# Stick-breaking attention: two query blocks per output bank and per copy, two output banks, four score buffers, four staging rows

**Trace summary.** How to read it: one execution, slowest core, us unless ns; L and a number is a source line. 1 busy time by engine, 2 the same in 40 slices (tenths; PEclk the granted TensorE clock), 3 DMA queues, 4 the chain that set the end, 5 groups by cost and what they waited for, 6 DMA issues and landing times. The chain is left out here.

```text
span 2915.0 us, 43748 instructions
## 1 busy us (share of the span) xinstructions
PE 2725.5 (93%) x14835; PEld 2233.3 (77%) x14835; DVE 1845.9 (63%) x2853; ACT 1370.3 (47%) x2508; POOL 925.3 (32%) x839
## 2 busy tenths in 40 slices
PE   6999977879999989996999899999999899999998
PEld 5888864757777767875888688887888787878787
DVE  5343438868889875546666755666556758484853
ACT  4222224758888873414444555565555424242421
POOL 0010100746667641210000122333322434444442
PEclk9999988989999999997999999999999999999999
DMA  5433345273323224333323343334544465656554
GB/s 174 108 81 92 83 133 75 59 198 90 76 63 77 59 79 131 101 126 112 102 86 109 108 145 110 111 112 141 173 140 137 116 154 109 159 103 171 101 113 86
DMA packets 291144, 328.23 MB, mean 113 GB/s; under 512 B 113816, under 2 KB 220320, under 8 KB 290720
## 3 DMA queue, kind: packets, MB, share of 16 engines
q1 hardware_dynamic: 276704, 291.96, 33.6%
q0 software_dynamic: 13824, 33.56, 7.8%
q10 hardware_dynamic: 464, 0.79, 0.1%
HBM read 206.57 MB, written 126.88 MB: 114 GB/s over the span
## 5 line engine op out<-in xcount | busy, mean ns | idle before, releaser
L3252 PE MATMUL f_ps_bank<-f_big,h_wv 128*128 128x512 f32 x1280 | 503.2, 393 | 28.5 <-DVE f_big L3098 19.1
L3253 PE MATMUL f_ps_bank<-f_big,h_wv 128*128 128x512 f32 x1280 | 500.6, 391 | 0.0
L3254 PE MATMUL f_ps_bank<-f_big,h_wv 128*128 128x512 f32 x1280 | 500.1, 391 | 0.0
L736 POOL TENSOR_TENSOR a_w<-a_on,a_left 128x512 f32<-128x512 f32 (+3 forms) x320 | 304.4, 956 | 154.8 <-DVE a_left L784 136.1
L2995 ACT ACTIVATE h_wv<-h_w_sum 128x512 fp32r<-128x512 f32 x252 | 159.0, 631 | 351.5 <-PE f_ps_bank L3254 349.2
L2938 POOL TENSOR_TENSOR h_w_sum<-h_w_raw 128x512 f32<-128x512 f32 x63 | 90.9, 1443 | 731.3 <-DMA h_w_raw<-in_w_up 453.2
L3252 PEld LDWEIGHTS f_ps_bank<-f_big,h_wv 128*128 128x128 f32 x1280 | 241.6, 189 | 86.2 <-issue 30.4
L3254 PEld LDWEIGHTS f_ps_bank<-f_big,h_wv 128*128 128x128 f32 x1280 | 241.8, 189 | 50.6
L3253 PEld LDWEIGHTS f_ps_bank<-f_big,h_wv 128*128 128x128 f32 x1280 | 241.9, 189 | 49.4
L3094 DVE TENSOR_TENSOR h_wv<-h_w_raw,h_wv 128x512 fp32r<-128x512 f32 x189 | 170.9, 905 | 155.8 <-ACT h_wv L2995 151.7
L2995 ACT ACTIVATE h_wv<-h_w_raw 128x512 fp32r<-128x512 f32 x189 | 118.9, 630 | 195.7 <-PE f_ps_bank L3254 180.0
(11 more groups left out here) (401 smaller groups left out, 6119.6 us busy)
## 6 DMA issues: line engine op xcount, KB each, us to landing
h_w_raw<-in_w_up SPq DMA_DIRECT2D x32, 1024.0 KB, 6.7
a<-h_xr SPq DMA_DIRECT2D x128, 256.0 KB, 3.4
h_w_raw<-a SPq DMA_DIRECT2D x32, 1024.0 KB, 5.2
h_raw<-in_w_down SPq DMA_DIRECT2D x32, 512.0 KB, 6.6
out<-h_xr POOLq DMA_DIRECT2D x64, 256.0 KB, 4.5
out<-h_xr POOLq DMA_DIRECT2D x32, 512.0 KB, 5.6
p_xt<-in_x SPq DMA_DIRECT2D x16, 512.0 KB, 4.8
q<-p_raw SPq DMA_DIRECT2D x64, 128.0 KB, 2.5
```

Source lines behind the costliest of these rows:

```text
L736: pool.tensor_tensor(w[m % WS][:, 0:k1 - k0], on[m % ONS][:, 0:k1 - k0], left[a][i % 2][:, at + k0 + 1:at + k1 + 1], ALU.mult).then_inc(we ...
L3252: pe.matmul(o, wv(i, 0)[:, k, :], hv(i, 0)[:, k, :], start=(k == 0), stop=False)
L3253: pe.matmul(o, wv(i, 0)[:, k, :], hv(i, 1)[:, k, :], start=False, stop=False)
L3254: mm = pe.matmul(o, wv(i, 1)[:, k, :], hv(i, 0)[:, k, :], start=False, stop=(k == KH - 1))
```

**Starting point.**

| what | value |
| --- | --- |
| time, median of 3 | 2918.43 us (2918.28 to 2919.48) |
| the profiled execution's own time | 2917.92 us |
| its span, the page's measure | 2915.0 us |
| granted TensorE clock, mean | 0.973 |
| TensorE busy (PE), whole span | 2725.5 us, 93% |
| VectorE busy (DVE), whole span | 1845.9 us, 63% |
| first to last TensorE product of the attention | 608.3 to 1063.7 us |
| outputs copied by VectorE (L805) | 64, median 292 ns |

**Computes.**

```python
def block(args):                      # one block of 128 queries
    qi, i = args
    logits = jnp.einsum('bqhd,bkhd->bhqk', qi, k, preferred_element_type=jnp.float32) * scale
    mask = key_pos[None, :] < q_pos[:, None]
    log_beta = jax.nn.log_sigmoid(logits)
    log_1m_beta = jnp.where(mask, jax.nn.log_sigmoid(-logits), 0.0)
    after = lax.cumsum(log_1m_beta, axis=3, reverse=True) - log_1m_beta
    w = jnp.where(mask, jnp.exp(log_beta + after), 0.0)
    return jnp.einsum('bhqk,bkhd->bqhd', w.astype(v.dtype), v)
```

**Patch.** Two blocks of queries, even and odd, now share one bank of outputs, side by side, and there are two such banks, used by turns. VectorE copies both blocks at once (256 columns, 32 copies in place of 64), with a lag of 11 slots in place of 9. A bank's first product waits for the copy of the pair before the last. The eighth bank of the accumulator memory comes from the scores, which have four buffers in place of five; the lead of the scores stays 4. There are four staging rows in place of two, each with its own semaphore.

```diff
-    ZS, ONS, WS, WTS = 5, 6, 6, 8
-    LEAD, TURN_LAG, ACT_LAG, DVE_LAG, GATHER_LAG, Y_LAG = 4, 3, 7, 5, 7, 9
+    ZS, ONS, WS, WTS = 4, 6, 6, 8
+    LEAD, TURN_LAG, ACT_LAG, DVE_LAG, GATHER_LAG, Y_LAG = 4, 3, 7, 5, 7, 11
...
-        yt = sb("yt", [P, 2, BANK])
+        yt = sb("yt", [P, 4, BANK])
...
-        y_ps = ctx.enter_context(nc.psum_tensor("a_ps_y", [P, BANK], F32))
+        y_ps = [ctx.enter_context(nc.psum_tensor(f"a_ps_y{b}", [P, BANK], F32)) for b in range(2)]
...
-        y_stored = [sem(f"y_stored{h}") for h in range(2)]
+        y_stored = [sem(f"y_stored{part}") for part in range(4)]
...
-                    wait(sp, y_copied, s * BLOCKS + (part + 1) * 4)
-                    sp.dma_start(yt_dram[s * P:(s + 1) * P, part * BANK:(part + 1) * BANK], yt[:, part % 2, :]
-                                 ).then_inc(y_stored[part % 2], DMA)
+                    wait(sp, y_copied, (s * BLOCKS + (part + 1) * 4) // 2)
+                    sp.dma_start(yt_dram[s * P:(s + 1) * P, part * BANK:(part + 1) * BANK], yt[:, part, :]
+                                 ).then_inc(y_stored[part], DMA)
...
-                if last and a == 1:
-                    part = s * 4 + i // 4
+                if last and a == 1 and i % 2:
+                    part = i // 4
+                    two = slice((i % 4 - 1) * P, (i % 4 + 1) * P)
                     wait_gathered(dve, m + 1)
-                    wait(dve, y_stored[part % 2], part // 2 * DMA)
-                    dve.tensor_copy(yt[:, part % 2, i % 4 * P:(i % 4 + 1) * P], y_ps[:, 0:P]
-                                    ).then_inc(y_copied, 1)
+                    wait(dve, y_stored[part], s * DMA)
+                    dve.tensor_copy(yt[:, part, two], y_ps[i // 2 % 2][:, 0:2 * P]).then_inc(y_copied, 1)
...
-                    wait(pe, y_copied, blocks_of[m])
+                    if i % 2 == 0:
+                        wait(pe, y_copied, blocks_of[m] // 2 - 1)
...
-                        mm = pe.matmul(y_ps[a * HEAD:(a + 1) * HEAD, 0:P], v[a][(2 * s + half) % 3][:, cols],
+                        mm = pe.matmul(y_ps[i // 2 % 2][a * HEAD:(a + 1) * HEAD, i % 2 * P:(i % 2 + 1) * P], v[a][(2 * s + half) % 3][:, cols],
```

More of the change, by code:

```diff
@@ L711, in _ @@
                 else:
-                    sp.wait_ge(y_stored[0], (2 * s + 1) * DMA)
+                    sp.wait_ge(y_stored[0], STEPS * DMA)
                     ahead.load_ys(sp, yt_dram, ahead_loaded)
@@ L715, in _ @@
             sp.wait_ge(ahead_loaded, ahead.FIRST_LOADS * DMA)
-            for part in range(2):
-                sp.wait_ge(y_stored[part], 2 * STEPS * DMA)
+            for part in range(4):
+                sp.wait_ge(y_stored[part], STEPS * DMA)
         @block.gpsimd
```

**Outcome.** Slower: a run takes 0.56% more time than it did.

The kernel after takes 2935.42 us, the median of five runs (2930.85 to 2936.07), against 2918.32 us before; the ratio of the times is 1.0056, 95% interval 1.0044 to 1.0067. It is slower by 0.56%, some 16 us. The profiled execution took 2933.98 us, with a span of 2931.9 us (2915.0 before).

A forecast was written before the change was run, and what follows sets the result against it. TensorE, busy 443.4 of 456 us, was taken to set the attention's pace. From 2918.4 us, less 6 at the outputs, plus 12 at the scores, came 2924 us, with a range of 2910 to 2946.

The forecast's parts named there:

- a loss of 12 us at the scores: In the attention, scores wait for a scan one later than before; taken as 12 us, from 10 to 16 us.
- a gain of 6 us at the outputs: In the attention, two output banks and four staging rows remove waits at output copies; taken as 6 us, from 4 to 7.
- one stall of 0.15 to 0.25 us for each of the 64 query blocks, 10 to 16 us: Attention scores: TensorE stalls for a later scan, 0.15 to 0.25 us per query block, 10 to 16 us in all.
- I put the gain at 4 to 7 us: Attention outputs: removing TensorE's waits for the output copy, held by staging-row stores, was to win 4 to 7 us.
- the change can win only TensorE's 12.6 us of idle time: Attention: TensorE's work stays as it is, so only its 12.6 us idle, partly the stage's start, can be won.
- the 4.0 us that the prediction counted: Attention outputs: TensorE waited 4.0 us in two places for the output copy, itself held by a staging-row store.
- VectorE is not the limit, so this time counts only as slack: Attention outputs: VectorE's removed waits (27.0 and 8.7 us) and half its 64 copies' fixed part count only as slack.
- The strongest way to the other side: Attention: VectorE's 35.7 us of waits become lead, scans always in time, 7 us won, 2911 us; faster by over 0.2%: 0.23.
- the 35.7 us of waits at the outputs: Attention: VectorE's waits of 27.0 us for gathered outputs and 8.7 us for stores, which were to fall away.

**Why the prediction came out as it did.**

The prediction said 2924 us, slower, as a loss of 12 us at the scores and a gain of 6 us at the outputs; 2935.4 us were measured, 1.0056 times the time before. The side and both mechanisms hold; both terms were sized at about half of what the runs showed (27 and 11 us).

**The main cause: the score waits for the scan of its own iteration.** A slot is one head's piece of keys, and each iteration scans one. With five score buffers and scores made four slots ahead, a score waited for the scan of the iteration before; with four buffers it waits for the scan of its own. In the fixed order, VectorE makes this scan after a copy of turned weights (every third group) that waits for TensorE's turn of two iterations before. So TensorE waits for VectorE, which had waited for TensorE. In the whole attention the weight loads of scores waited 30.7 us for scans in 96 places, against 6.9 us in 39 places before. Shown by runs: four score buffers alone, in the kernel before, took 2978.8 us (ratio 1.0221). All five buffers kept and the scores made five slots ahead in place of four, which gives the same wait for the scan of the own iteration, took 2978.4 us (1.0211), the same. And the change itself with the scores three slots ahead and ScalarE's copies of turned weights one slot earlier, still with four buffers, took 2905.9 us (0.9965). In this last run the waits for scans were 6.2 us. So the lack of an iteration between scan and score is the cause, and not the number of buffers by itself.

**The loss was mis-sized: "one stall of 0.15 to 0.25 us for each of the 64 query blocks, 10 to 16 us".** The change lost 27 us against the kernel with five score buffers, paired copies and four staging rows on one output bank (1.0056 less 0.9963 is 0.93% of 2918 us), and as much against itself with the scores three slots ahead and ScalarE's copies one slot earlier (1.0056 less 0.9965). Either kernel differs from the change by more than the one hand-over, so this is near to its price and not exactly it. The traces before and after agree: scan by scan, the change falls behind by 5.7 to 7.9 us in each of the four steps, 28 us in all, and wins back some 4 us at each of the three boundaries between them. The failed term is the length of a stall more than their count. In the kernel after 64 waits for scans were over 0.22 us, against 2 before, and they took 24.9 us, 0.39 us each in place of 0.15 to 0.25 us. They don't come once for a block either: 41 of the 64 blocks had one to four. That stalls would be long could be read ahead: in the kernel before, 193 of the 320 scores began before the scan four slots back had ended. The loop is as tight as that: in a stall at 857 us of the kernel after, a copy of 0.56 us and a scan of 0.95 us stand between the turn's end at 855.79 us and the score at 857.30 us.

**The gain was mis-sized: "I put the gain at 4 to 7 us", since "the change can win only TensorE's 12.6 us of idle time".** Paired copies and four staging rows with five score buffers took 2904.0 us (0.9963), a gain of 0.37% or 11 us. The term left out is the clock. In the kernel before, at each of three boundaries between steps (pairs of heads), the output copy waited 2.7 to 3.1 us for a store, TensorE stood for 1.7 to 2.7 us, and then its granted clock fell to 0.50 for a while: the stretches of 8 us that begin at 736, 848 and 960 us have a mean of 0.79. An estimate of what was lost by that is 3 x 8 x 0.21 = 5 us, beside 6.7 us of waits: the 4.0 us that the prediction counted, and 2.7 us at the third boundary, where TensorE waited for a copy of turned weights behind the held output copy. The two traces side by side give 4 to 5 us for each boundary and nothing between them, so the gain is that of the staging rows, and half as many copies gave none that can be seen. This is read from the traces; no run has the rows without the pairs. With the rows free, the clock stayed at 1.00 at all three boundaries. That recent activity decides between half and full clock is what the Trainium skill states ("TensorE: Matmul & The Clock Gate", Part 1: The HAM clock gate); the trace agrees, with 0.50 at 964 to 966 us in the kernel before behind an idle stretch of 2.66 us, and 1.00 from 621 to 957 us in the kernel with free rows, where TensorE had no idle stretch.

**"VectorE is not the limit, so this time counts only as slack."** By busy shares that is so, 393 of 474 us. But a wait of VectorE ahead of a scan is passed on to the score once no iteration lies between scan and score. The change with the output copies two slots earlier, as they stood before, took 2953.1 us (1.0127), 21 us more for 32 copies, 0.65 us for each. The larger lag of the output copies in the change therefore kept its loss from being 21 us larger. With all 64 copies at the old place, on one bank and two staging rows, the loss was 2.2%.

**"The strongest way to the other side", VectorE's freed waits become lead and scans are always in time.** Of the 35.7 us of waits at the outputs 4.1 us stayed, and the rest did not become lead, since VectorE can't run ahead of the turns: its waits for them rose from 23.6 to 70.3 us over the attention.

A step of the experiments failed too. Scores three slots ahead, with nothing else moved, were expected at 2912 to 2922 us and took 3001.1 us: the waits for scans fell to 2.9 us, but the turns then waited 103.9 us in 123 places, in 106 of them until a ScalarE copy had ended that stood behind two sigmoids of a fresh score. Lead and ScalarE's lag must move together.

What stays open: how much the second output bank is worth by itself. With it, four score buffers, scores three slots ahead and ScalarE's copies one slot earlier, 2905.9 us (0.9951 to 0.9979), and without it and with five buffers, 2904.0 us (0.9949 to 0.9978), can't be told apart; no kernel with both five score buffers and two output banks was run, as that would be nine banks, one more than any kernel here has. ScalarE's copies one slot earlier with the scores still four ahead were not run either. And at the start of the attention the granted clock differs between the traces (616 to 624 us: 0.79 before, 0.68 after, 1.00 with free rows and five score buffers); 1.1 us of the change's loss and 2.7 us of that kernel's gain arise before the 20th scan, and no run says why.

**What to carry to other kernels.**

When a buffer is taken from a ring between two engines with fixed orders, work out which iteration's result the producer now waits for, and what the consumer waits for ahead of that result in the same iteration; if that is the producer again, the two engines form a loop that costs time though neither has more work. Moving the lead and every lag that hangs on it by one slot can pay for the missing buffer. Busy shares don't show such a loop. Nor does the idle time of the busiest engine show all that its stalls cost: look for stalls of a few us that repeat at boundaries, as each may cost a stretch at half clock on top.

**What the runs showed of the hardware.**

- In the kernel before, an idle stretch of TensorE of 1.7 to 2.7 us was followed, 1.5 to 2 us after work had begun again, by a granted clock of 0.50 for some us. Shorter ones (of those over 0.15 us) left the clock at 1.00: up to 0.4 us, 21 times in the kernel after from 722 to 1064 us, and up to 1.1 us, 108 times in the run with scores three slots ahead from 624 to 1144 us.
- One VectorE copy of 128x256 from the accumulator memory took 399 ns, two of 128x128 took 2 x 292 ns: 185 ns less for a pair, 18.3 us down to 12.8 us in all.
- Waits that the view of waits put to GpSimd (64.9 us, the run with scores three slots ahead) were for the most part ScalarE's: in the one followed in the timeline GpSimd had ended 0.66 us before the turn and ScalarE's copy 0.07 us before it, and in the whole attention a ScalarE copy was the last to end in 63 of 77 such waits.
